# Attention of a hybrid layer: scores computed keys by queries, one unit per half of the queries of a head pair

## The edit

Attention is done in 8 units: 4 head pairs times 2 halves of 512 queries. For a unit, the scores are computed twice. The first computation is as before, queries on the partitions, but with the high part of the keys alone; only the row maximum is taken from it. The second one has keys on the partitions (128 keys by 512 queries, 10 key tiles for each of 2 heads, 2 matmuls each), and the negated maxima enter it as 4 more rows of the contraction. ScalarE takes the exponential of these tiles, which go straight into the matmuls with the values, so the probabilities are not transposed. GpSimd adds up the exponentials over the 10 key tiles (9 additions of 128x512 for each head), two matmuls with ones sum over the partitions, and VectorE takes the reciprocal of 128x512 in four pieces and multiplies the unit's output once. The first scores of the next unit are computed among the second scores of this one. The query transposes of the first two units move into the inverse transform ahead of attention, the last channel group of the convolution is finished on VectorE during unit 0, w_out is loaded and split during units 6 and 7, and the projection of tile 0 follows directly.

```diff
+    wo_hi = [at(f"wo_hi{k}", [P, DM], kb, fp32r) for k, kb in enumerate((88, 92, 96, 100, 104, 108, 139, 143))]
+    wo_lo = [at(f"wo_lo{k}", [P, DM], kb, fp32r) for k, kb in enumerate((175, 155, 147, 159, 182, 186, 190, 194))]
+    wo = at("wo", [P, 4, DM], 56)
+    ms_hi = at("ms_hi", [P, 2, DK, P], 214, fp32r)
+    ms_lo = at("ms_lo", [P, 2, DK, P], 167, fp32r)
...
-        sp.wait_ge(S["kT_ok"], len(KROUND))
         sp.wait_ge(S["z_ps"], HC)
+        sp.dma_start(blk[HD:HD + 4, :, :], t["blk"].rearrange("r (a b) -> r a b", b=P)).then_inc(S["blk_in"], 16)
...
-        sp.wait_ge(S["pve_ok"], 2 * NPAIR)
         for k in range(4, DK):
             load_wo(k)
+        sp.wait_ge(S["den_ps"], NU)
...
-        with pool.Fori(0, NPAIR * STEPS // 4) as g:
-            for m in range(4):
-                pool.wait_ge(S["rs_ok"], g * 4 + m + 1)
-                pool.tensor_tensor(prob[:, m, :], prob[:, m, :], prcp[:, m:m + 1].to_broadcast([P, KT * P]),
-                                   ALU.mult).then_inc(S["pn_ok"], 1)
+        for u in range(NU):
+            if u >= 2:
+                pool.wait_ge(S["den_ps"], u - 1)
+            for kt in range(1, KT):
+                for hh in (0, 1):
+                    pool.wait_ge(S["ex_ok"], tile_of(u, kt, hh) + 1)
+                    total, now = acc[:, u % 2, hh, :], probT[:, (u * KT + kt) % PR, hh, :]
+                    so_far = probT[:, u * KT % PR, hh, :] if kt == 1 else total
+                    last = pool.tensor_tensor(total, so_far, now, ALU.add)
+                last.then_inc(S["sum_ok"], 1)
+                pool.drain()
...
+                if c == HC - 1 and k2 == 2:
+                    pe.wait_ge(S["z_ok"], HC - 1)
+                    for q in range(4):
+                        query_transposes(q // 2, q % 2, bank[q])
...
-        def scores(s, j, a, z):
-            half, hh, qt = s // 8, s // 4 % 2, s % 4
-            ps = bank[3 * (s % 2) + j][:, 0:(z - a) * P]
-            q = qT[:, hh, (4 * half + qt) * P:(4 * half + qt + 1) * P]
-            pe.matmul(ps, q, kT_hi[:, hh, a * P:z * P], start=True, stop=False)
-            return pe.matmul(ps, q, kT_lo[:, hh, a * P:z * P], start=False, stop=True)
-
-        def values(r, s):
-
+        def scores(u, s, first):
+
+            hh, qt = s // 4, s % 4
+            if s % 4 == 0:
+                pe.wait_ge(S["qT_ok"], 2 * u + hh + 1)
+            for ps, (a, z) in zip(range(first, first + 3), THIRDS):
+                last = pe.matmul(bank[ps][:, 0:(z - a) * P], qT[u % 3][:, hh, qt * P:(qt + 1) * P],
+                                 kT_hi[:, hh, a * P:z * P], start=True, stop=True)
+            last.then_inc(S["s_ps"], 1)
...
+            pe.wait_ge(S["qT_ok"], min(2 * u + 4, 2 * NU))
+            pe.matmul(bank[7][HD:HD + 4, 0:P], nmax[:, u % 2, hh, :], ident[:, :], start=True, stop=True
+                      ).then_inc(S["nm_ps"], 1)
+
+        def turned_scores(u, kt, hh):
+
+            n = tile_of(u, kt, hh)
+            if kt == 0:
+                pe.wait_ge(S["nm_ok"], 2 * u + hh + 1)
+            need(pe, "ex_ok", n - 1)
+            ks = slice(kt * P, (kt + 1) * P)
+            pe.matmul(bank[3 + hh][:, :], kT_hi[:, hh, ks], qT[u % 3][:, hh, :], start=True, stop=False)
+            pe.matmul(bank[3 + hh][:, :], kT_lo[0:KROWS, hh, ks], qm[u % 3][0:KROWS, hh, :], start=False, stop=True
+                      ).then_inc(S["st_ps"], 1)
+
+        def values(u, kt):
+
+            if kt == 0:
+                need(pe, "mix_ok", u - 1)
+                pe.wait_ge(S["qT_ok"], min(2 * u + 4, 2 * NU))
+            for hh in (0, 1):
+                pe.wait_ge(S["ex_ok"], tile_of(u, kt, hh) + 1)
+                last = pe.matmul(bank[5 + u % 2][hh * HD:(hh + 1) * HD, :], v_all[:, kt, hh * HD:(hh + 1) * HD],
+                                 probT[:, (u * KT + kt) % PR, hh, :], start=(kt == 0), stop=(kt == KT - 1))
+            last.then_inc(S["pv_ps"], 1)
...
+        def denominators(u):
+
+            pe.wait_ge(S["sum_ok"], (u + 1) * (KT - 1))
+            need(pe, "nm_ok", min(2 * u + 4, 2 * NU))
+            need(pe, "mix_ok", u)
+            for hh in (0, 1):
+                last = pe.matmul(bank[7][hh * HD:(hh + 1) * HD, :], ones[:, 0:HD], acc[:, u % 2, hh, :], start=True, stop=True)
+            last.then_inc(S["den_ps"], 1)
+
+        pe.wait_ge(S["kone_ok"], 1)
...
+        for s in range(8):
+            if s == 1:
+                pe.wait_ge(S["z_ok"], HC)
+            need(pe, "mx_ok", s - 1)
+            scores(0, s, 3 * (s % 2))
+            if s >= 1:
+                for _ in range(5):
+                    pe.matmul(bank[6][:, 0:P], ident[:, :], ident[:, :], start=True, stop=True)
+            if s == 5:
+                maxima_rows(0, 0)
+        maxima_rows(0, 1)
+        for u in range(NU):
+            ahead = u + 1 < NU
             for kt in range(KT):
...
-                    last = pe.matmul(bank[V_BANK][hh * HD:(hh + 1) * HD, :], v_all[:, kt, hh * HD:(hh + 1) * HD],
...
-        def attend(r, kind):
-            for s, rounds in enumerate(ROUNDS[kind]):
...
-                    if what == "p":
-                        b, (a, z) = (s - LAG) % STEPS, TROUND[n]
-                        if n == 0:
-                            pe.wait_ge(S["pn_ok"], r * STEPS + (s - LAG + 1))
-                        for kt in range(a, z):
-                            last = pe.transpose(bank[6 + k % 2][:, (kt - a) * P:(kt - a + 1) * P],
-                                                prob[:, b % 4, kt * P:(kt + 1) * P], ident[:, :])
...
-                    if s == 0 and kind != "first":
...
-                    scores(s, 0, *TROUND[0])
-                transposes(2)
-                if kind != "tail":
-                    scores(s, 1, *TROUND[1])
-                    scores(s, 2, *TROUND[2]).then_inc(S["s_ps"], 1)
...
-                if s == V_SLOT[1] or (s == V_SLOT[0] and kind != "first"):
-                    copied(pe, r, kind, thirds_done(kind, s) - 1)
...
-                    values(r, s)
...
+                    turned_scores(u, kt, hh)
+                if ahead and kt < 8:
+                    pe.wait_ge(S["mx_ok"], 8 * (u + 1) + kt)
+                    scores(u + 1, kt, 0)
+                if kt > 0:
+                    values(u, kt - 1)
+                elif u > 0:
+                    values(u - 1, KT - 1)
+                if kt == 1 and u > 0:
+                    denominators(u - 1)
+                if kt == 5 and u + 2 < NU:
+                    query_transposes(u + 2, 0, bank[5 + (u + 1) % 2])
+                    query_transposes(u + 2, 1, bank[7])
+                if kt == 7 and ahead:
+                    maxima_rows(u + 1, 0)
+                if kt == 9 and ahead:
+                    maxima_rows(u + 1, 1)
+        values(NU - 1, KT - 1)
+
+
...
-            for half in (0, 1):
...
-                    if half == 1 and k == DK // 2 + 1 and not (isinstance(i, int) and i == 0):
-                        route(i - 1, h, 1 - par)
...
-                                  k == 0, k == DK - 1)
+            order = [(half, k) for k in range(DK) for half in (0, 1)] if i == 0 else [
+                (half, k) for half in (0, 1) for k in range(DK)]
+            for half, k in order:
+                if i == 0 and half == 0:
+                    pe.wait_ge(S["wo_ok"], k + 1)
+                if half == 1 and k == DK // 2 + 1 and i > 0:
+                    route(i - 1, h, 1 - par)
+                cs = slice(half * 512, (half + 1) * 512)
+                last = split3(pe, bank[2 * par + half][:, :], ms_hi[:, par, k, :], ms_lo[:, par, k, :],
+                              wo_hi[k][:, cs], wo_lo[k][:, cs], k == 0, k == DK - 1)
             last.then_inc(S["o_ps"], 1)
+            if i == 0:
+                denominators(NU - 1)
...
                            ).then_inc(S["kT_ok"], 1)
+
...
+        def high_mix(i, par):
+            need(act, "o_ps", i - 1)
+            act.wait_ge(S["mix_ok"], NPAIR if i < TT // 2 else NU)
+            act.activation(ms_hi[:, par, 0:4, :], mix_at[:, :, i * P:(i + 1) * P], ACT.Copy)
+            act.activation(ms_hi[:, par, 4:8, :], mix_hy[:, :, i * P:(i + 1) * P], ACT.Copy).then_inc(S["mshi_ok"], 1)
+
+        def high_wo(k):
+            act.wait_ge(wo_in[k % 4], 32 if k < NPAIR else 48)
+            act.activation(wo_hi[k][:, :], wo[:, k % 4, :], ACT.Copy).then_inc(S["wohi_ok"], 1)
...
-        def soften(r, kind):
-            for s, rounds in enumerate(ROUNDS[kind]):
...
-                        act.activation(prob[:, e % 4, :], psum[:, SET * (e % 2):SET * (e % 2) + KT * P], ACT.Exp,
-                                       bias=nmax[:, e % 4:e % 4 + 1], accum_out=psums[:, e % 4:e % 4 + 1]
-                                       ).then_inc(S["p_ok"], 1)
...
-            need(act, "o_ps", i - 1)
...
+        for u in range(NU):
...
+            for kt in range(KT):
+                for hh in (0, 1):
+                    g = u * KT + kt
```

(191 more changed lines are left out.)

167 lines of the change are left out of this document (43 added, 124 removed).

## The computation

```python
D_MODEL, SEQ, CTX_LEN = 1024, 1024, 256
HEAD_DIM, N_Q_HEADS, N_KV_HEADS = 64, 8, 2        # 1280 keys = 1024 latent + 256 context

def attend(q, k_all, v_all):
    s = jnp.einsum("bqgrd,bkgd->bgrqk", q, k_all, preferred_element_type=F32) * (HEAD_DIM ** -0.5)
    p = jax.nn.softmax(s, axis=-1).astype(v_all.dtype)
    return jnp.einsum("bgrqk,bkgd->bqgrd", p, v_all)

def reference(...):
    ...
    attn_x = latent_attention(q, k, v, kc, vc)                  # 1024 x 512
    hy_x = hyena_mixer(hx @ w_h, kern_x, ...)                   # 1024 x 512
    mix_x = jnp.concatenate([attn_x, hy_x], axis=-1) @ w_out[l] # 1024x1024 @ 1024x1024
    x = x + g1 * mix_x
    hx2 = modulate(rms_norm(x, norm2_g[l]), sh2, sc2)
    x = x + g2 * expert_choice_ffn(hx2, w_router[l], w_gate[l], w_up[l], w_down[l])
    return x
```

## The kernel as it stood

| what | value |
|---|---|
| time before, median of 3 | 2446.52 us (2445.75 to 2451.37) |
| the profiled execution's own time | 2444.95 us |
| its span in the trace | 2443.1 us |
| TensorE busy | 2300.2 us (94%) |
| VectorE busy | 1791.4 us (73%) |
| ScalarE busy | 1502.7 us (62%) |
| GpSimd busy | 327.3 us (13%) |
| mean granted clock of TensorE | 0.977 of full speed |

### Its profile

The page is one execution under the profiler, slowest core; times in us unless marked ns, Lnnn a source line. Parts: engine busy times, 40 slices in busy tenths (PEclk is TensorE's granted clock), DMA queues, the critical chain, the costliest instruction groups (busy, mean ns, idle before and its releaser), DMA issues.

```text
span 2443.1 us, 28201 instructions
## 1 busy us (share of the span) xinstructions
PE 2300.2 (94%) x10814; PEld 1787.4 (73%) x10814; DVE 1791.4 (73%) x1545; ACT 1502.7 (62%) x1512; POOL 327.3 (13%) x205
## 2 busy tenths in 40 slices
PE   7998998979998957999999999999999999999998
PEld 4367884556665746888888888888888888888886
DVE  5256445365554458889889889898898898898895
ACT  2165210256664434768768768768778778777774
POOL 0037002146561000000000000000000000000000
PEclk9999999989999978999999999999999999999999
DMA  7864104010001356999999999999999999999994
GB/s 251 314 203 117 56 26 170 9 37 1 0 1 52 129 220 239 354 366 392 368 368 397 359 372 397 366 364 397 366 366 396 364 367 393 366 375 388 365 371 139
DMA packets 216954, 646.16 MB, mean 264 GB/s; under 512 B 17369, under 2 KB 46557, under 8 KB 216195
## 3 DMA queue, kind: packets, MB, share of 16 engines
q1 hardware_dynamic: 210058, 622.86, 68.6%
q0 software_dynamic: 5888, 20.97, 3.1%
q10 hardware_dynamic: 888, 0.70, 0.1%
HBM read 615.12 MB, written 20.97 MB: 260 GB/s over the span
## 4 chain that ended last, share of the span: by engine, by line
PE 66%; issue 14%; POOL 6%; DVE 5%; ACT 5%; POOLq 2%; DMA 1%; DVEq 0%; ACTq 0%; SPq 0%
PE psum L311 19%; PE psum L313 19%; PE psum L312 19%; POOL prob L789 5%; PE psum L225 3%; ACT hring L1487 2%; DVE lring L1954 1%; PE psum L1158 1%; ACT xf L1467 1%; PE psum L236 1%; DVE hidT_lo L1974 1%; POOL rtmp L758 1%; ACT hidT_hi L1499 1%; POOLq L751 1%; POOLq L760 1%
## 5 line engine op out<-in xcount | busy, mean ns | idle before, releaser
L1954 DVE TENSOR_TENSOR lring<-wring,hring 128x2048 fp32r<-128x2048 f32 (+1 forms) x544 | 1143.8, 2130 | 164.1 <-ACT hring L1487 162.3
L1487 ACT ACTIVATE hring<-wring 128x2048 fp32r<-128x2048 f32 (+1 forms) x544 | 967.9, 1792 | 320.9 <-PE psum L313 304.0
L311 PE MATMUL psum<-hring,xe_hi 128*128 128x512 f32 (+1 forms) x1408 | 548.0, 389 | 3.3 <-ACT xf L1467 3.3
L313 PE MATMUL psum<-hring,xe_lo 128*128 128x512 f32 (+1 forms) x1408 | 542.9, 386 | 0.0
L312 PE MATMUL psum<-lring,xe_hi 128*128 128x512 f32 (+1 forms) x1408 | 542.0, 385 | 0.0
L311 PEld LDWEIGHTS psum<-hring,xe_hi 128*128 128x128 f32 x1408 | 264.4, 188 | 55.3 <-issue 3.7
L313 PEld LDWEIGHTS psum<-hring,xe_lo 128*128 128x128 f32 x1408 | 264.2, 188 | 51.8
L312 PEld LDWEIGHTS psum<-lring,xe_hi 128*128 128x128 f32 x1408 | 264.5, 188 | 49.0
L311 PE MATMUL psum<-hring,hidT_hi 128*128 128x512 f32 x672 | 263.4, 392 | 5.3 <-DVE hidT_lo L1974 5.3
L313 PE MATMUL psum<-hring,hidT_lo 128*128 128x512 f32 x672 | 261.6, 389 | 0.0
L312 PE MATMUL psum<-lring,hidT_hi 128*128 128x512 f32 x672 | 261.5, 389 | 0.0
(11 more groups left out here) (302 smaller groups left out, 2798.5 us busy)
## 6 DMA issues: line engine op xcount, KB each, us to landing
wring<-in_w_down SPq DMA_DIRECT2D x160, 1024.0 KB, 7.5
wring<-in_w_gate SPq DMA_DIRECT2D x128, 1024.0 KB, 9.1
wring<-in_w_up SPq DMA_DIRECT2D x128, 1024.0 KB, 9.0
wring<-in_w_gate SPq DMA_DIRECT2D x128, 352.0 KB, 4.0
wring<-in_w_up SPq DMA_DIRECT2D x128, 352.0 KB, 5.7
wmod<-in_w_mod SPq DMA_DIRECT2D x24, 1024.0 KB, 7.1
wring<-in_w_down SPq DMA_DIRECT2D x16, 512.0 KB, 7.8
wh<-in_w_in SPq DMA_DIRECT2D x12, 512.0 KB, 4.0
```

The costliest lines, as they stand in the source:

```text
L311: pe.matmul(ps, hi, w_hi, start=first, stop=False)
L313: return pe.matmul(ps, lo, w_hi, start=False, stop=last)
L1487: last = act.activation(hring[u % RH][:, 0:c], wring[u % RW][:, 0:c], ACT.Copy)
L1954: last = v.tensor_tensor(l[:, 0:c], w[:, 0:c], hi[:, 0:c].bitcast(fp32), ALU.subtract)
```

## Forecast, written ahead of the run

GpSimd and the exchange with VectorE were to set 28 us a unit; attention ending near 737 instead of 766 us, plus some 9 us from the hole behind it, gave about 38 us: 2409 us, range 2385 to 2438.

## Timing with the edit

Change in run time: -0.5%.

| | median us | all or range |
|---|---|---|
| before, same chip | 2447.23 | 2445.75 to 2452.34, 5 runs |
| after | 2438.49 | 2434.12 to 2438.79, 5 runs |

The ratio is 0.995, 95% interval 0.9939 to 0.9961: the kernel got faster by about 8.7 us. The profiled execution took 2438.79 us with a span of 2437.0 us. TensorE is busy 95% of it, VectorE 75%, ScalarE 59%, GpSimd 15%, and its mean granted clock is 0.979.

What follows compares the result with a forecast made beforehand.

Steps and rivals of the forecast that it cites:

- the sum of TensorE's work in a unit: Attention: a new unit's passes and transposes on TensorE were added up to some 24.5 us.
- so TensorE has slack: Attention: with some 24.5 us of work in a 28 us unit, TensorE would no longer set the pace.
- the bare price of a pass: TensorE in attention: a 512-column pass was said to add 0.22 us (21.7 us over 98).
- The price of a dropped transpose: TensorE in attention: 0.15 us a transpose (31.0 over 205), so 80 dropped probability transposes save 12 us a unit.
- the forecast 28: Attention: each new unit takes 28 us, set by GpSimd and the exchange with VectorE; eight units take 224.
- Others take over: Attention: GpSimd, about 27 us a unit, and VectorE, about 21 us, set the pace instead of TensorE.
- The exchange with VectorE: Attention: VectorE answers TensorE in turn, as first scores have one set of banks; with GpSimd this sets 28 us a unit.
- The estimates of both engines' operations: Attention: about 1 us a reciprocal piece on VectorE, 1.254 us for each of 18 GpSimd additions of 128x512.
- one of eight equal units: Attention: all eight units were put at 28 us each, 224 us in all, the first one included.
- the way to lose: Attention: GpSimd's additions run at 2.445 us beside VectorE, 44 us a unit, kernel near 2540 us; chance of slower 0.08.
- The lead-in: Ahead of the units: eight first-score rounds from about 498 us take 15 us.
- The hole behind attention: Behind attention: the 11 us stretch with TensorE busy 6.17 us at clock 0.69 nearly goes, some 9 us gained.

## Looking back

### Why the prediction missed

Forecast were 2409 us (2385 to 2438) and a gain of 38 us; measured were 2438.49 us and 8.7 us. The direction was right; the gain was forecast more than four times too large.

**The main cause: TensorE still sets attention, and the new order gives it no less work than the old one: a unit takes 29.0 us of its time, where 24.5 us were forecast.** That TensorE sets the pace is shown: with nearly all reciprocals left out it is busy 179.33 of 180 us at full clock, and a unit lasts 29.02 us. In the kernel after, the units in the middle last 30.0 us, as a wait for VectorE adds 1.0 us. The kernel before took 30.6 us for the same queries, but 1.9 us of that were waits:

```profile
560.00:740.00 180.00, 168.75 (x1004) 115.26 (x1003) 99.74 (x145) 114.69 (x196) 107.04 (x47) 0.98 0.00 1
```

TensorE is busy 168.75 of 180 us at a granted clock of 0.98, which makes 28.7 of the 30.6 us. One of the old steps, without a hole, shows the same:

```profile
628.31 1.04 PE L1026 MATMUL psum<-ident,prob 128*128 128x128 f32 x8
629.17 0.50 PE L1003 MATMUL psum<-kT_hi,qT 128*128 128x512 f32 x1
629.51 0.39 PE L1004 MATMUL psum<-kT_lo,qT 128*128 128x512 f32 x1
629.74 0.38 PE L1026 MATMUL psum<-ident,prob 128*128 128x128 f32 x2
629.88 0.48 PE L1003 MATMUL psum<-kT_hi,qT 128*128 128x512 f32 x1
...
630.67 1.04 PE L1026 MATMUL psum<-ident,prob 128*128 128x128 f32 x8
```

It takes 2.36 us (628.31 to 630.67). Eight of them, 8.8 us for the values and some 0.9 us for eight query transposes make 28.6 us. So the second computation of the scores, the denominators and the seams (the time lost where one kind of matmul follows another) cost TensorE as much as the dropped transposes gave back, and the 0.6 us that a unit gained come from shorter waits.

**The step that failed** is the sum of TensorE's work in a unit, 24.5 us, and with it "so TensorE has slack". It put the new matmuls at the bare price of a pass in a long run of one kind (0.22 us for 512 columns). In the new order fp32r scores and float32 values alternate every key tile (a tile of 128 keys, ten in a unit). By the starts in the trace, four passes of turned scores (the second computation, keys by queries) take 1.05 us and not 0.89, the first scores 0.68 us instead of 0.57, the values 1.01 instead of 0.88. Ten key tiles and eight first scores make some 3.8 us, and the two small matmuls that turn the maxima into rows, left out of the sum, another 0.6. With the values grouped in twos and nearly no reciprocals, one avoided round trip between the kinds was seen to save 0.39 us. That the seams of all tiles add up to the whole difference is a sum over the trace; no run took them away alone. Grouping the values in twos and nothing else gave 2435.34 us and left attention as long as it was, 240.5 us from the first unit to the projection.

The price of a dropped transpose was too high as well. The 0.15 us were busy time divided by the count, and in short groups the last instruction's end overlaps the next group. By the starts above, eight transposes take 0.86 us and two 0.14, so ten take 1.0 us and 80 take 8 us, not 12. And the 0.22 us had been read from float32 passes with the values that run side by side, and were given to fp32r passes, which start 0.23 us apart: that this fits so closely is luck. So is a unit that came out only 2 us above the forecast 28: the forecast had it set by GpSimd and VectorE, with 3.5 us of slack for TensorE.

**"Others take over" was wrong for the most part.** GpSimd was named as setting the unit. With its additions nearly gone the middle units fell only from 30.0 to 29.8 us, so it doesn't. The exchange with VectorE costs 1.0 us a unit through the division: with the reciprocals nearly gone the kernel took 2430.15 us. The estimates of both engines' operations were good: 0.92 us a reciprocal piece for about 1 us, 1.275 us an addition for 1.254.

**Unit 0 was taken as one of eight equal units** and is the second largest miss: 37.1 us instead of 28. The last channel group of the convolution runs on VectorE there, on operations with two SBUF inputs, beside GpSimd's additions; 7 of its 16 operations on 256 columns take about 1.49 us instead of 0.42, and 4 more are held in part. With the additions nearly gone and the channel group in place unit 0 lasted 28.8 us; with the channel group put back ahead of attention it lasted 27.7 us but started 7.7 us later, and the kernel took 2437.95 us. So moving that work under unit 0 gained nothing. The mechanism was in the forecast, as the way to lose (additions at 2.445 us); what the trace shows is the other side, VectorE being held while GpSimd's additions slow from 1.27 to at most 1.47 us. The Trainium skill, "SBUF — State Buffer", section "Who interferes with whom", says that a VectorE instruction with two SBUF inputs contends with a GpSimd instruction that reads SBUF, and one with at most one SBUF input, outside the 2-port perf modes, does not; the trace agrees, as the operations with two inputs grow and the row maxima from PSUM keep their 1.49 us in all units.

**The lead-in** was forecast to end at 513 us; unit 0 starts at 517.15 us, as the first scores come at 501.3 us instead of about 498. The query transposes now stand in the inverse transform ahead of them; part is spread, as the same code reached its first scores at 499.0 us in two of the other runs. **Unit 7**, without first scores, takes 23.85 us instead of 28, which gives 4 us back. These terms together explain attention's end: 4.2 + 9.1 + 11.7 (six middle units) - 4.2 make 20.8 us, 757.8 instead of 737. The hole behind attention, next, gives 7.5 of the 29.5 us by which the whole forecast was off.

**The hole behind attention** was forecast to nearly go, for 9 us; from attention's end to the first matmul of the experts only 1.5 us were gained (177.9 us instead of 179.4). The projection does start at once, but the last four low parts of w_out reuse tiles that the additions read, GpSimd's additions end at 765.0 us, and TensorE waits. TensorE in the kernel after:

```profile
763.16 0.39 PE L314 MATMUL psum<-wo_hi,ms_lo 128*128 128x512 f32 x1
766.38 0.79 PE L312 MATMUL psum<-wo_hi,ms_hi 128*128 128x512 f32 x1 [2.83 <-DVE wo_lo L1844]
766.97 0.63 PE L313 MATMUL psum<-wo_lo,ms_hi 128*128 128x512 f32 x1
767.39 0.63 PE L314 MATMUL psum<-wo_hi,ms_lo 128*128 128x512 f32 x1
...
787.72 1.97 PE L1061 MATMUL psum<-ident,xn 128*128 128x128 f32 x8 [4.08 <-DVE xn L1912]
...
789.91 0.63 PE L313 MATMUL psum<-wo_lo,ms_hi 128*128 128x512 f32 x1
790.34 0.63 PE L314 MATMUL psum<-wo_hi,ms_lo 128*128 128x512 f32 x1
```

Behind each wait matmuls start 0.43 us apart instead of 0.23, the lower of the clock's two levels (granted clock 0.50 from 766.10 to 769.50 us), for some 3 and 5.6 us. The second wait, 4.08 us, has the first tile's residual on its path, and VectorE now does unit 7's division, 3.4 us of reciprocals, ahead of that. But with nearly no reciprocals the wait was still 3.17 us: then the residual waited for its load of x, which is issued only behind the last denominators. So the reciprocals alone account for 0.9 us of it. With the additions nearly gone the first wait vanished, the second stayed at 4.09 us, and the stretch took 173.6 us.

What stays open: how the 3.8 us of seams in a unit divide between the change of kind, the half-width weights and the transposes, as every run changed more than one.

### What to carry to other kernels

Price both sides of a change in the same way. Split the old pace into the engine's own work and its waits first (here 28.7 and 1.9 of 30.6 us). Price old and new work by starts, in a place that alternates in the same way, or add a seam for each change of kind: passes in a long run are too cheap, and busy time divided by the count is too dear for short groups. Before moving work under a stretch where another engine is said to have slack, ask which of its operands lie in SBUF and who else reads there, and treat the first and the last round of a pipeline as rounds of their own.

### What the runs showed of the hardware

Two float32 matmuls with 64 columns of weights each, writing the two halves of the output partitions, run side by side: four passes of 512 columns of both together take 1.01 us, and two passes of one alone also take 1.01 us. Parting them cost about 10 us a unit and 70 us in all (2508.33 us). This had been so in the kernel before, too, and the "0.22 us a pass" read from it was about half of what a pass alone takes. The Trainium skill, "TensorE: Matmul & The Clock Gate", Part 3, says of matmuls that use part of the array that several can run concurrently in it; this trace agrees, at twice the rate for two.

Between fp32r and float32 matmuls a round trip cost TensorE about 0.39 us here, read from a pair of key tiles whose values had been put in one block (and the reciprocals nearly left out), part of it on either side: the first fp32r pass behind float32 ones takes 0.34 to 0.35 us to the next start instead of 0.23, and eight float32 passes in one block take 1.87 us instead of 2 times 1.01. The half-width weights of the values are not the only reason: in the kernel before, the first fp32r pass behind the full-width float32 transposes also took 0.34 us.
